# Replicated meta weights in differential attention, and a reordered opening with one-row loads

## The edit

In the opening, the first chunk of weights is loaded in two halves, the first gain as one row of 4 KB that two matmuls with a row of ones spread over the partitions, and the positions as one row that two small matmuls turn into columns. Both loads go out from ScalarE's queue. A small sine stands ahead of ScalarE's first work. The angle steps are done for sine and cosine together and stand partly ahead of the first tile's norm and partly between the two tiles; the real sine and the tables come earlier, and small loads go behind the third chunk. In the differential attention the weights of the 16 meta keys are written eight times, with a factor of 0.25, so that transposes, copies and value matmuls have 128 rows in place of 32.

```diff
...
@@ -256,7 +256,8 @@
         mhalf = sm[:, 432:448]
...
-        posf = sm[:, 480:482]
+        pos_row = ar[0:1, 5120:5120 + T]
+        posf = ps[4][:, 0:2]
         lamv = gb[:, 0:4, :]
         meta_in = ar[0:META, 5120:6144]
         mt = ar[:, 7168:7296].rearrange("p (a n) -> p a n", a=KT)
@@ -268,7 +269,7 @@
         kss = sm[0:64, 668:672]
         osd = sm[:, 672:720]
         m_st = sm[0:META, 720:723]
-        pos_i = sb("pos_i", [P, 2], I32)
+        pos_i = sb("pos_i", [1, T], I32)
...
@@ -279,6 +280,8 @@
         kcd = tmp[0:64, 640:768]
         w2 = tmp[:, 1536:1600]
         gain_row = tmp[:, 0:D]
+        gain_in = ar[0:1, 4096:4096 + D]
+        ones_row = tmp[0:1, 1664:1664 + P]
 
         def q8(tt, p):
             return qr[:, tt, 512 * p:512 * p + 512].rearrange("p (h d) -> p h d", d=HD)
@@ -371,14 +374,11 @@
                     sp.wait_ge(S["lo_ready"], chunks[n - RAW][5] + chunks[n - RAW][3])
                 sp.dma_start(raw[:, n % RAW, 0:a * b].rearrange("p (a b) -> p a b", a=a), view).then_inc(S[f"raw{n % RAW}"], 16)
 
-            weights(0)
+            first_view = chunks[0][0]
+            sp.dma_start(raw[:, 0, 0:SLOT].rearrange("p (a b) -> p a b", a=2), first_view[:, 0:2]).then_inc(S["raw_first"], 16)
+            sp.dma_start(raw[:, 0, SLOT:2 * SLOT].rearrange("p (a b) -> p a b", a=2), first_view[:, 2:4]).then_inc(S["raw0"], 16)
             sp.dma_start(xres[:, 1, :], xd[:, 1, :]).then_inc(S["ld_x1"], 16)
-            rows(rows_in[0:8], io["norm_mix_g"].rearrange("l (a p) -> (l a) p", p=P))
-            rows(rows_in[8:24], io["b_gate"].rearrange("l (a p) -> (l a) p", p=P))
-            rows(rows_in[24:56], io["a_cmp_pos"].rearrange("o k (a b) d -> (o k a) (b d)", b=2))
             weights(1)
-            sp.dma_start(ar[:, 0:G_END], io["c_stage"]).then_inc(S["ld_stage"], 16)
-            sp.dma_start(pos_i[:, :], io["positions"].rearrange("b (t p) -> p (b t)", p=P), allow_slow_non_contiguous=True).then_inc(S["ld_pos"], 16)
...
@@ -386,6 +386,10 @@
                     j = (0, 0, 4, 5)[i]
                     sp.dma_start(gb[:, j, :], v.partition_broadcast(P)[:, 0]).then_inc(S["ld_gb"], 16)
             weights(2)
+            rows(rows_in[0:8], io["norm_mix_g"].rearrange("l (a p) -> (l a) p", p=P))
+            rows(rows_in[8:24], io["b_gate"].rearrange("l (a p) -> (l a) p", p=P))
+            rows(rows_in[24:56], io["a_cmp_pos"].rearrange("o k (a b) d -> (o k a) (b d)", b=2))
+            sp.dma_start(ar[:, 0:G_END], io["c_stage"]).then_inc(S["ld_stage"], 16)
...
@@ -761,6 +765,15 @@
                         norm_transposes(n, 0)
 
 
+            pe.wait_ge(S["ones"], 1)
+            pe.wait_ge(S["ld_gain0"], 16)
+            for half in range(2):
+                mm(ps[2 + half][:, :], ones_row, gain_in[:, 512 * half:512 * half + 512], start=True, stop=True).then_inc(S["gain_ps"], 1)
+                if half == 0:
+                    pe.wait_ge(S["pos_row"], 1)
+                    for t in range(2):
+                        last = mm(posf[:, t:t + 1], pos_row[:, P * t:P * t + P], ones_row[:, 0:1], start=True, stop=True)
+                    last.then_inc(S["pos_ps"], 1)
             pe.wait_ge(S["ld_cst"], 16)
 
             norm_transposes(0, 0)
@@ -1037,10 +1050,11 @@
                 if h >= 1:
                     pe.wait_ge(S["d_wt"], 2 * h)
                 w = tmp[:, 896 * (h % 2):896 * (h % 2) + 448]
+                wm = xn[:, 1408 + T * (h % 2):1408 + T * (h % 2) + T]
                 for j, c in enumerate((0, 160, 320)):
                     nc.tensor.transpose(ps[4][:, P * j:P * j + P], w[:, c:c + P], ident)
-                nc.tensor.transpose(ps[5][0:MP, 0:P], w[:, 128:160], ident)
-                nc.tensor.transpose(ps[5][0:MP, P:T], w[:, 288:320], ident).then_inc(S["d_tr"], 1)
+                nc.tensor.transpose(ps[5][:, 0:P], wm[:, 0:P], ident)
+                nc.tensor.transpose(ps[5][:, P:T], wm[:, P:T], ident).then_inc(S["d_tr"], 1)
 
             def d_pv(h):
                 pe.wait_ge(S["d_wt"], 2 * h + 2)
@@ -1050,10 +1064,10 @@
                 o = ps[6 + h % 2]
                 vh = dv[:, :, P * h:P * h + P]
                 mm(o[:, 0:P], wt[:, 0:P], vh[:, 0], start=True, stop=False)
-                mm(o[:, 0:P], wt[0:MP, 384:512], vh[0:MP, 2], start=False, stop=True)
+                mm(o[:, 0:P], wt[:, 384:512], vh[:, 2], start=False, stop=True)
                 mm(o[:, P:T], wt[:, P:T], vh[:, 0], start=True, stop=False)
                 mm(o[:, P:T], wt[:, T:384], vh[:, 1], start=False, stop=False)
-                mm(o[:, P:T], wt[0:MP, 512:640], vh[0:MP, 2], start=False, stop=True).then_inc(S["d_pv"], 1)
+                mm(o[:, P:T], wt[:, 512:640], vh[:, 2], start=False, stop=True).then_inc(S["d_pv"], 1)
 
             def br_sb_tile(f):
                 if f < 2:
@@ -1173,7 +1187,10 @@
                 while nxt[0] < min(n, NSUB):
                     s = nxt[0]
                     c = sub_of[s][0]
-                    act.wait_ge(S[f"raw{c % RAW}"], 16 * (c // RAW + 1))
+                    if s:
+                        act.wait_ge(S[f"raw{c % RAW}"], 16 * (c // RAW + 1))
+                    else:
+                        act.wait_ge(S["raw_first"], 16)
                     if s >= RING:
                         act.wait_ge(S["sub_used"], s - RING + 1)
                     nc.scalar.copy(split(w_hi, s), rawsub(s)[0]).then_inc(S["hi_ready"], 1)
@@ -1185,7 +1202,8 @@
                     act.wait_ge(S["x_new"], 4 * n - 4 + 2 * tt + half + 1)
                 elif half == 0:
                     act.wait_ge(S[f"ld_x{tt}"], 16)
-                A(ps[2 * half + tt][:, :], xres[:, tt, 512 * half:512 * half + 512], ACT.Square, scale=float(D) ** -0.5, accum_out=st_ss[:, n, tt, half:half + 1])\
+                junk = ps[2 * half + tt if n else 6 * tt + half]
+                A(junk[:, :], xres[:, tt, 512 * half:512 * half + 512], ACT.Square, scale=float(D) ** -0.5, accum_out=st_ss[:, n, tt, half:half + 1])\
                     .then_inc(S["n_sq"], 1)
 
             def norm_hi(n, tt):
@@ -1334,8 +1352,11 @@
                                    ps[4 + i][:, :].rearrange("p (a n) -> p a n", a=4)).then_inc(S["ot_hi"], 1)
 
 
-            act.dma_start(gain_row, io["norm_gains"][0:1, :].partition_broadcast(P)[:, 0]).then_inc(S["ld_gain0"], 16)
+            act.dma_start(gain_in, io["norm_gains"][0:1, :]).then_inc(S["ld_gain0"], 16)
+            act.dma_start(pos_i[:, :], io["positions"]).then_inc(S["ld_pos"], 16)
             act.dma_start(cst[:, :], io["c_keep"]).then_inc(S["ld_cst"], 16)
+            act.wait_ge(S["conv"], 2)
+            A(sm[:, 0:1], sm[:, 540:541], ACT.Sin).then_inc(S["act"], 1)
             norm_stats(0, 0, 0)
             norm_stats(0, 0, 1)
             split_hi_to(1)
@@ -1343,13 +1364,13 @@
             split_hi_to(2)
             norm_stats(0, 1, 0)
             norm_stats(0, 1, 1)
+            act.wait_ge(S["staged"], 1)
+            A(tmp[:, 0:128], tmp[:, 128:256], ACT.Sin).then_inc(S["staged"], 1)
             split_hi_to(4)
             norm_hi(0, 1)
...
-            act.wait_ge(S["staged"], 1)
-            A(tmp[:, 0:128], tmp[:, 128:256], ACT.Sin).then_inc(S["staged"], 1)
...
@@ -1632,12 +1653,16 @@
                 if tt == 0:
                     dve.wait_ge(S["n_sq"], 4 * n + 2)
                     V.tensor_scalar(st_var[:, c:c + 1], st_ss[:, n, 0, 0:1], st_ss[:, n, 0, 1:2], EPS, ALU.add, ALU.add).then_inc(S["n_ss"], 1)
-                dve.wait_ge(S[f"ld_gain{n}"], 16)
+                if n:
+                    dve.wait_ge(S[f"ld_gain{n}"], 16)
+                else:
+                    dve.wait_ge(S["gain_ps"], 2)
                 dve.wait_ge(S["n_rstd"], 2 * n + tt + 1)
                 for half in range(2):
                     a = 512 * half
+                    gain = gain_row[:, a:a + 512] if n else ps[2 + half][:, :]
                     V.scalar_tensor_tensor(out=xn[:, D * tt + a:D * tt + a + 512], in0=xres[:, tt, a:a + 512], scalar=st_rs[:, c:c + 1],
-                                           in1=gain_row[:, a:a + 512], op0=ALU.mult, op1=ALU.mult).then_inc(S["n_xn"], 1)
+                                           in1=gain, op0=ALU.mult, op1=ALU.mult).then_inc(S["n_xn"], 1)
 
             def rope_item(i, done_act, bank, heads, tab, tt, out, norm_i):
 
@@ -1878,76 +1903,70 @@
 
             V.memset(mhalf, -0.5).then_inc(S["conv"], 1)
             V.memset(sm[:, 540:604], 0.0).then_inc(S["conv"], 1)
-            norm_apply(0, 0)
-            split_lo_to(1)
-            norm_lo(0, 0)
-            split_lo_to(2)
-            norm_apply(0, 1)
-            split_lo_to(4)
-            norm_lo(0, 1)
+            V.memset(ones_row, 1.0).then_inc(S["ones"], 1)
 
             dve.wait_ge(S["ld_pos"], 16)
+            V.tensor_copy(pos_row, pos_i[:, :]).then_inc(S["pos_row"], 1)
             dve.wait_ge(S["ld_cst"], 16)
-            link(V.tensor_copy(posf, pos_i[:, :]))
```

(77 more changed lines are left out.)

## The computation

```python
def rms_norm(x, gain):                       # opening: the first norm
    xf = x.astype(jnp.float32)
    y = xf * lax.rsqrt(jnp.mean(xf * xf, axis=-1, keepdims=True) + EPS)
    return (y * gain.astype(jnp.float32)).astype(x.dtype)

def rope(x, positions):                      # opening: the angles, their sine and cosine
    half = HEAD_DIM // 2
    inv_freq = ROPE_THETA ** (-jnp.arange(half, dtype=jnp.float32) * 2.0 / HEAD_DIM)
    ang = positions.astype(jnp.float32)[:, :, None, None] * inv_freq
    cos, sin = jnp.cos(ang), jnp.sin(ang)
...
def diff_attn_block(q, k, v, lam, slopes, qpos, kpos, qcid, kcid):
    s = jnp.einsum('bhcqd,bhckd->bhcqk', q, k).astype(jnp.float32) * (DF_HEAD_DIM ** -0.5)
...
    p = jax.nn.softmax(s, axis=-1)
    w = p[:, :, 0] - lam * p[:, :, 1]
    return jnp.einsum('bhqk,bhkd->bhqd', w.astype(v.dtype), v)
```

## The kernel as it stood

| | before |
|---|---|
| median of 3 runs | 829.86 us (827.22 to 830.07) |
| profiled execution: its time | 827.25 us |
| its span | 825.4 us |
| TensorE busy | 788.0 us, 95% |
| VectorE busy | 553.3 us, 67% |
| ScalarE busy | 426.3 us, 52% |
| GpSimd busy | 115.9 us, 14% |
| mean granted TensorE clock | 0.997 |
| share of TensorE in the chain that ended last | 81% |
| share of VectorE in it | 10% |

### Profiler output for the unedited kernel

One profiled execution on the slowest core, in us unless ns is written; L12 is line 12 of the kernel. 1 busy time (PEld: TensorE's weight loads), 2 busy tenths in 40 slices (PEclk: granted clock), 3 DMA queues, 4 the chain that ended last, 5 costly groups with the idle time before them and its releaser, 6 DMA issues.

```text
span 825.4 us, 13238 instructions
## 1 busy us (share of the span) xinstructions
PE 788.0 (95%) x5146; PEld 687.7 (83%) x5146; DVE 553.3 (67%) x916; ACT 426.3 (52%) x832; POOL 115.9 (14%) x108
## 2 busy tenths in 40 slices
PE   4989999998999899999999999999998999999996
PEld 3768987776898678999988998889996888888885
DVE  5897977746987664446637666776766565666665
ACT  5436647834547544446436445553544444545553
POOL 1243114511635220000000000013001000000000
PEclk9999999999999999999999999999999999999998
DMA  8746310224442245553442544333653647664641
GB/s 310 223 152 184 134 52 12 93 91 149 153 154 103 80 140 164 173 182 106 153 138 71 176 129 128 127 103 112 222 180 126 205 131 256 200 201 156 207 151 51
DMA packets 93501, 121.26 MB, mean 147 GB/s; under 512 B 8760, under 2 KB 69616, under 8 KB 93440
## 3 DMA queue, kind: packets, MB, share of 16 engines
q1 hardware_dynamic: 92432, 117.68, 43.8%
q0 software_dynamic: 432, 1.57, 0.6%
q10 hardware_dynamic: 576, 1.17, 0.4%
HBM read 119.37 MB, written 1.05 MB: 146 GB/s over the span
## 4 chain that ended last, share of the span: by engine, by line
PE 81%; DVE 10%; issue 3%; POOL 1%; ACT 1%; POOLq 0%; DVEq 0%; ACTq 0%
PE banks L425 18%; PE banks L427 17%; PE banks L426 17%; PE banks L469 8%; PE banks L471 4%; DVE w_lo L1619 3%; PE banks L1032 1%; PE banks L432 1%; PE banks L431 1%; PE banks L530 1%; PE banks L612 1%; PE banks L566 1%; PE banks L578 1%; PE banks L655 1%; PE banks L692 1%
## 5 line engine op out<-in xcount | busy, mean ns | idle before, releaser
L1619 DVE TENSOR_TENSOR w_lo<-raw,w_hi 128x1024 fp32r<-128x1024 f32 x216 | 269.7, 1258 | 106.4 <-ACT w_hi L1179 104.4
L1179 ACT CAST w_hi<-raw 128x1024 fp32r<-128x1024 f32 (+1 forms) x217 | 225.4, 1047 | 148.1 <-PE banks L427 104.6
L425 PE MATMUL banks<-h,w_hi 128*128 128x256 f32 (+1 forms) x512 | 149.8, 293 | 0.7 <-DVE w_lo L1619 0.7
L426 PE MATMUL banks<-h,w_hi 128*128 128x256 f32 (+1 forms) x512 | 145.7, 284 | 0.0
L427 PE MATMUL banks<-h,w_lo 128*128 128x256 f32 (+1 forms) x512 | 145.1, 283 | 0.0
L425 PE MATMUL banks<-w_hi,h 128*128 128x512 f32 (+1 forms) x288 | 114.9, 399 | 12.1 <-DVE w_lo L1619 6.6
L427 PE MATMUL banks<-w_hi,h 128*128 128x512 f32 (+1 forms) x288 | 112.2, 390 | 0.0
L426 PE MATMUL banks<-w_lo,h 128*128 128x512 f32 (+1 forms) x288 | 111.9, 388 | 0.0
L425 PEld LDWEIGHTS banks<-h,w_hi 128*128 128x128 f32 x512 | 96.2, 188 | 3.5 <-issue 2.0
L469 PE MATMUL banks<-h,w_hi 128*128 128x512 f32 x288 | 99.1, 392 | 0.0
L427 PEld LDWEIGHTS banks<-h,w_lo 128*128 128x128 f32 x512 | 96.7, 189 | 0.0
(11 more groups left out here) (339 smaller groups left out, 1362.2 us busy)
## 6 DMA issues: line engine op xcount, KB each, us to landing
raw<-in_w_in SPq DMA_DIRECT2D x24, 1024.0 KB, 5.2
raw<-in_a_w_in SPq DMA_DIRECT2D x14, 1024.0 KB, 5.8
raw<-in_w_ffn_gate SPq DMA_DIRECT2D x11, 1024.0 KB, 5.3
raw<-in_w_ffn_up SPq DMA_DIRECT2D x11, 1024.0 KB, 5.4
raw<-in_w_ffn_down SPq DMA_DIRECT2D x11, 1024.0 KB, 5.0
raw<-in_b_w_in SPq DMA_DIRECT2D x9, 1024.0 KB, 5.3
raw<-in_w_gate SPq DMA_DIRECT2D x8, 1024.0 KB, 5.7
raw<-in_a_w_out SPq DMA_DIRECT2D x4, 1024.0 KB, 5.1
```

Of the source, the lines that this page charges most:

```text
L425: mm(o, lh, rh, start=start, stop=False)
L426: mm(o, lh, rl, start=False, stop=False)
L1179: nc.scalar.copy(split(w_hi, s), rawsub(s)[0]).then_inc(S["hi_ready"], 1)
L1619: V.tensor_tensor(split(w_lo, s), rawsub(s)[0], split(w_hi, s).bitcast(F), ALU.subtract).then_inc(S["lo_ready"], 1)
```

## A guess before measuring

The prediction took TensorE to set the time, busy for 95% of the span. Its terms, 1.3 + 2.7 + 4.6 = 8.6 us off 829.86, gave 821.3 us, range 816.0 to 827.0.

## Timing with the edit

Change in run time: -1.5%.

| | before | changed |
|---|---|---|
| median | 829.34 us (827.22 to 830.07, 4 runs) | 816.29 us (816.10 to 816.54, 4 runs) |
| ratio | | 0.9847 (95% interval 0.9828 to 0.9866) |
| span of the profiled execution | 825.4 us | 814.1 us |
| TensorE busy | 788.0 us, 95% | 786.1 us, 97% |
| VectorE busy | 553.3 us | 552.7 us |

The kernel became 13.05 us faster by the medians, and 11.3 us by the two traces. The profiled execution of before took 827.25 us, near the lowest of its runs, so the traces show less than the medians.

What follows compares the result with a forecast made beforehand.

Steps and rivals of the forecast that it cites:

- An earlier start of the first weight matmul: Opening: half a chunk and one scale row let ScalarE's first weight conversion start sooner; estimated 1 to 2 us, 1.3 taken.
- the way to a slower kernel: Unchanged or slower, about 831 us: angle work holds back the first norm and matmuls keep their pace at 128 rows.
- its own two costs: In the slower case: first norm held back 1 us in the opening, and 0.22 us per head in the differential attention.
- VectorE gets ahead: Opening: earlier, paired angle steps put VectorE about 2.5 us ahead; 2.7 of TensorE's 4.1 us waits come back.
- only move: Opening: the head tables, made sooner, were said to change only their place; no gain was counted.
- Differential attention: Ten value matmuls per head all at 128 rows: net 0.57 us saved for each of 8 heads, 4.6 us.
- The saving: Differential attention: ten value matmuls per head take 1.10 us in place of 1.89, so 0.79 is saved.
- VectorE's added work: Differential attention: VectorE writes 256 weights where it wrote 32, under 0.40 us added per head, 0.22 taken.

## Looking back

### Why the prediction was right, and which terms were mis-sized

The direction and the two places of the gain were right. The predicted 8.6 us were too few: the medians fell by 13.05 us (829.34 to 816.29), the traces by 11.3. The time lies only 0.3 us above the low end of the range, 816.0 us, and the changed kernel with its angle steps behind the first norm took 815.90: that the range still held it was in part luck. The prediction was a sum of three terms, and one of them failed.

**An earlier start of the first weight matmul, 1.3 us: this step failed.** The start moved from 12.41 to 12.12 us, by 0.3. The first weight conversion did come from 9.35 to 5.66 us, so the term had the right cause in ScalarE's wait, but followed only that one path. The other went through VectorE: its angle steps now stood ahead of the first norm, waited 1.87 us for the constants, and held the norm's sums until 7.61 us although they were ready at 5.6. The prediction had named this only as the way to a slower kernel, at about 831 us; its own two costs, 1 us and 8 x 0.22, make 829.86 + 2.8 = 832.6.

The size of the term was about right for the loads, but not for the order of work in which they came. With the same loads and with both norms ahead of the angle steps, TensorE started at 10.81 us, and the second token tile came at 16.77 us against 18.48 in the kernel before; that lead of 1.6 us was still there at 55.75 us (57.37 in the kernel before). With only the first norm ahead of the angle steps the first matmul came at 10.61 us, and yet the time fell only from 816.29 to 815.90 us. There the sine, which waits for the angle steps, still stood in ScalarE's order ahead of the conversions for the second tile, and that tile came at 17.77 against 18.29 us in the changed kernel. What an earlier start is worth was set by the second tile.

**VectorE gets ahead, 2.7 us back from TensorE's waits for low halves: right in kind, too small.** The low halves are the low parts of the weights, which VectorE makes. All 4.1 us of these waits between 20 and 60 us went, not just the longest. Counted from start to start of the matmuls, at their pace of 0.23 us, the four waits had cost 5.1 us, 2.9 of it the longest, so the idle time shown was itself too small a measure. The same matmuls that started at 27.0 and 65.8 us now start at 26.8 and 60.4, so this stretch is 5.2 us shorter. The step at fault is the sentence that the head tables "only move". In the kernel before, the longest wait lay right behind them (timeline of the kernel before; VectorE builds the tables, subtracts a low half, and TensorE goes on):

```profile
53.63 0.69 DVE L1939 TENSOR_TENSOR ar<-ar,gb 128x512 f32<-128x512 f32 x1
54.36 1.61 DVE L1941 TENSOR_TENSOR ar<-ar,gb 128x256 f32<-128x256 f32 x2
56.00 2.36 DVE L1619 TENSOR_TENSOR w_lo<-raw,w_hi 128x1024 fp32r<-128x1024 f32 x2
...
57.37 0.47 PE L425 MATMUL banks<-w_hi,h 128*128 128x512 f32 x1 [2.68 <-DVE w_lo L1619]
```

They moved from a place where TensorE waited for VectorE to one where it did not. With the tables alone put back, the kernel took 817.62 us, 1.3 more than the changed one, with a wait of 1.42 us behind them. The rest goes with VectorE's lead from shorter and earlier angle steps: the first rotation starts at 29.35 us in place of 31.97, and all rotations keep their spacing of 6.1 us (the 24 matmuls that TensorE does meanwhile take 5.5, so VectorE is the slower of the two here), so the lead of 2.6 us is carried to the end of them and the shorter waits of 0.80, 0.32 and 0.31 us are gone. That this work is the cause was shown in one piece: with the same loads, but the angle steps, the sine and the tables in their old form and places, the waits were back with 4.3 us and the kernel took 822.29 us.

**Differential attention, 8 heads at 0.57 us, 4.6 us: right, and a little small.** Measured: 821.67 us with this part alone put back, so 5.4 us. The mechanism was shown apart: when in the kernel before only the two products of 32 rows were put side by side, the value stretch fell from 1.89 to 1.53 us and the time from 828.61 to 825.81 us. One change between 128 and 32 rows costs 0.18 us. The Trainium skill says in TensorEngine Tiling (Array Packing), under Key Properties, that a change of the tiling mode drains TensorE; under Available Configurations it lists matmuls of 32 rows apart from those of 128. The traces agree in that each change costs time, 0.18 us; a drain as such can't be seen in them. The saving was priced well, 0.79 us a head against 1.89 - 1.14 = 0.75. The term that was mis-sized is VectorE's added work, 0.22 us: its instruction grew by 0.29 - 0.18 = 0.11 us, and the value matmuls start only 2.08 - 2.01 = 0.07 us later in the turn. A turn of the loop fell by 9.66 - 8.95 = 0.71 us.

**The main cause** of the measured gain is therefore twofold: VectorE's part of the opening, shortened, begun sooner and with the tables out of the stretch where it is the slower engine (the same loads with the old order took 822.29 us against 816.29, 6.0 us), and the row changes in the differential attention (5.4 us). The new loads by themselves account for about 1 us by the medians; in the trace they bring TensorE 1.6 us ahead, most of which the changed kernel's own order gives away again.

**Left open.** Some 1.3 us of the opening's gain by times (6.9 us) are in no trace (5.6 us). The times of the kernel before spread over 827.1 to 830.1 us, those of the changed one over 816.1 to 816.5; a drop of the clock behind the long wait, as the trace with the old order shows it (1.35 us), would do that, but the one trace of the kernel before has a granted clock of 1.00 there (55 to 62 us). The mean granted clocks of sixteen other executions of it fit without deciding it: the four that took under 827.4 us have 0.9975 on average and the twelve over 828.3 us have 0.9962, which over 828 us makes 1.1 us; but the clock is also low (0.62) in the last 5 us of the trace, behind the last matmul. How much of VectorE's lead comes from joining the steps and how much from the earlier sine was not taken apart.

### What to carry to other kernels

Work of an engine off the critical path isn't free to move: look where the main engine waits for it, count its lead there, and put tables and other one-time work ahead of that stretch. When small matmuls with fewer rows stand between large ones, count the changes of rows, not the rows (0.18 us each here); putting them side by side halved the cost here, and padding them with repeated rows took it away. An earlier load helps only if no instruction ahead of its user waits for a later one: in the order of each engine, what waits for a late load belongs behind what waits for an early one. Look also at what the next tile waits for: work that is moved ahead of it on either engine can take an early start back (1.5 us here).

### What the runs showed of the hardware

The first weight matmuls of the opening start 0.43 us apart (12.68, 13.11, 13.53 us in the changed kernel), and from 16.37 us on 0.23 us apart, while the granted clock of the profile stands at 1.00 in both stretches. In the kernel with the new loads but the old order of VectorE's and ScalarE's work, matmuls of the same shape also start 0.43 us apart from 56 to 58 us, and there the granted clock reads 0.50. So the first of the opening are at the lower of the clock's two levels, 1.2 GHz, and the granted clock doesn't show it there. The pace rose at about 16.1 us in the changed kernel, 15.5 in the kernel before, 15.0 in the one that differs from the changed one only from 490 us on, and 14.3 in the one with the old order. The Trainium skill describes in TensorE: Matmul & The Clock Gate, Part 1, that the array runs at half its clock after idleness and that the moment of the rise varies between runs; these four traces agree, with rises from 14.3 to 16.1 us.

In the kernel with the old order, a wait of 2.69 us was followed by a mean granted clock of 0.66 over 5 us (55 to 60), and the seven matmuls behind it took 1.35 us longer than those behind the wait of 2.68 us in the kernel before. After that one the clock stayed at 1.00. A wait in the middle of dense work can cost more than its length, and need not.
